# Decoder trunk on 8 cores: h and C of the first two blocks from the unshifted norm, the shift as a bias, and a new order of all queues up to step 2

## The chip, the cores and the metric

One Trainium2 chip (trn2). The kernel runs on 8 cores, each with the same program and its own data: one prompt sequence of 2,048 tokens and 16 of the 128 sample sequences with 8 tokens each, so 2,176 tokens with 1,024 features a core. The metric is the device time in microseconds (us) of the slowest core.

## The reference, cut to what matters

```python
def mixer(h, gla_state, conv_state, w_in, w_gate_up, b_gate, gla_norm_g, w_conv, w_out):
    proj = h @ w_in
    q, k, v, gz, r, bg, cg, hin = jnp.split(proj, idx, axis=-1)
    logd = jax.nn.log_sigmoid((gz @ w_gate_up + b_gate).astype(jnp.float32)) / GATE_NORM
    o, gla_new = gla_recurrence(q, k, v, logd, gla_state)     # chunks of 16, exactly causal
    o = rmsnorm(o, gla_norm_g) * jax.nn.silu(r)
    u = cg * hin
    z = sum(w_conv[j] * u_full[:, j:j + L] for j in range(CONV_K))
    out = jnp.concatenate([o, bg * z], axis=-1) @ w_out

def layer(x, c, ...):
    mod = (jax.nn.silu(c) @ w_ada + b_ada)[:, None, :]
    sh1, sc1, g1, sh2, sc2, g2 = jnp.split(mod, N_MOD, axis=-1)
    h = rmsnorm(x, norm1_g) * (1 + sc1) + sh1
    m, gla_new, conv_new = mixer(h, ...)
    x = x + g1 * m
    h = rmsnorm(x, norm2_g) * (1 + sc2) + sh2
    f = jnp.square(jax.nn.relu(h @ w_up)) @ w_down
    x = x + g2 * f
```

A final norm follows; the outputs are y of both batches and the new states.

## The kernel before, in words

Everything lies features on partitions, tokens along the row. The mixing sub-layer takes the tokens in nine blocks: eight of 256 prompt tokens and, as block 5 (`IS`), the 128 sample tokens. The channel sub-layer follows in six blocks of up to 384 tokens. Each engine has a queue written out by hand (`tensor`, `scalar`, `vector`, `gpsimd`, `sync`), and semaphores join them: a name's first letter says who counts it up (p TensorE, a ScalarE, d VectorE, q GpSimd, s a transfer). An engine works its queue strictly in order.

A block i goes this way. `sync` loads x (`xload`, 1 MB). ScalarE squares it (`nsq`, L755), GpSimd adds the eight feature tiles in three halvings (`tree`, L1445), TensorE sums over the partitions with a matrix of ones (`nss`, L321), and ScalarE makes 1/root of it with a logarithm and an exponential (`nln`, L760 and L762). VectorE multiplies x by scale and root (`nm`, L1060), GpSimd adds the shift and writes bf16 (`hadd`, L1457). On that input TensorE makes the gate's down projection (`gz`, L338), the values (`vproj`, L351) and, all on line L302 in `chunk2`, h, C, r, k and q, and B. u is C times h (L1166), z the convolution of u (L1183, with the first tap by GpSimd in `zaf`, L1478, and the two last columns kept by `tail`, L1494). The gate goes through L395, L869 and a scan (L1149); `kt_att` (L369, L374) turns k and makes the attention products, `kzc` (ScalarE, L853) copies the turned k, `kv` (L407) makes the state's products, `omm` and `ss` (L468) the output and its norm, `om` (L1219) applies it, and `outp` (L518) is the output projection. `outr` adds it to x, and `sync` stores x to DRAM; the load of x of block i + 4 waits for the stores of block i, as it takes the same place.

From step n = 2 on, a step works the front half of block n and the back half of block n - 1. In TensorE's queue the step's order is gz, v, kt_att, h, gate, kv, C, products with w_ada, omm, r, nss of block n + 1, ss, k and q, B, output. The blocks 0 and 1 stand ahead of it, written out one by one.

The vectors scale, shift and so on come from silu(c) times w_ada, twelve slices of 1 MB with 512 columns: slices 0 and 1 are the scale of the first norm, 2 and 3 its shift, 4 and 5 its gate, 6 to 11 the second sub-layer's. `mod(q)` (L315) is 32 products with 17 columns. GpSimd's queue issues w_ada, w_in, w_out, w_up and w_down; the first ten MB are w_ada[0] to [3] and w_in[0] to [5] in that order, where w_in is v, h, C, r, kq, B. `MODS` says which later slices are multiplied in which step. In block 1 the square and the tree work in the place of w_out, in all others in one buffer.

## Time and profile before

| | us |
|---|---|
| median of 3 runs | 882.43 (879.32 to 882.9) |
| the profiled execution, its own time | 878.1 |
| its span on the slowest core, core 6 | 876.5 |
| spans of the 8 cores | 866.5 to 876.5 |
| TensorE busy with products on core 6 | 793.5 (91%) |
| VectorE, ScalarE, GpSimd busy | 422.1, 319.1, 235.3 |

A profile shows one core, here the slowest. A row of the timeline is start, duration, engine, line of the kernel, operation, result and inputs with their sizes, count, and in brackets how long the engine had been idle and what released it. Rows of several equal instructions are drawn together. PE is TensorE's products, PEld its weight loads, DVE VectorE, ACT ScalarE, POOL GpSimd, SPq the queue of SyncE. All tiles are parts of one tensor `mem`, and `pb` are the eight banks of PSUM, so lines tell operations apart.

### The profile page before, as it was taken

The page shows a single profiled execution, that of the slowest core. Times are in us where ns is not written, and L with a number is a line of the kernel's source. Part 1 is how long each engine was busy: PE and PEld are TensorE (multiplying, and loading weights), DVE is VectorE, ACT ScalarE, POOL GpSimd, SP SyncE. Part 2 cuts the span into 40 slices and gives each one's busy share as a digit, 9 for nine tenths or more (in the row PEclk, how much of TensorE's full clock was granted, in tenths as well). Part 3 has the DMA queues.
Part 4 walks back from the last instruction along what each step waited for, and adds up shares of the span by engine and source line. Part 5 has one row for each costly group of instructions (what it writes and reads, how often), then busy time and mean ns, then how long its engine had stood idle before and what let it go on. Part 6 is the DMA issues. An engine that isn't in the chain of part 4 may idle for free.

```text
span 876.5 us, 16977 instructions; the slowest of 8 cores (866.5 to 876.5 us)
## 1 busy us (share of the span) xinstructions
PE 793.5 (91%) x6095; PEld 555.2 (63%) x6104; DVE 422.1 (48%) x859; ACT 319.1 (36%) x632; POOL 235.3 (27%) x253
## 2 busy tenths in 40 slices
PE   0289999799898997899999999999999999999996
PEld 0158678688686775666555656565656565666885
DVE  0646984568649574744223541453144515431522
ACT  1135450534455345442323441344135313420422
POOL 5332631443444543220321122021102020201001
PEclk9999999999999999999999999999999999999999
DMA  9999947383231415889790300030002001200101
GB/s 177 179 172 206 184 74 148 117 185 105 98 99 51 145 45 102 138 170 187 172 169 16 145 1 1 12 133 1 1 37 108 2 1 44 77 1 1 74 1 49
DMA packets 22594, 79.47 MB, mean 91 GB/s; under 512 B 1904, under 2 KB 13040, under 8 KB 15984
## 3 DMA queue, kind: packets, MB, share of 16 engines
q0 software_dynamic: 5328, 37.78, 26.1%
q1 hardware_dynamic: 17184, 40.60, 13.4%
q8 instruction: 50, 0.82, 0.4%
q14 instruction: 32, 0.26, 0.1%
HBM read 96.04 MB, written 20.12 MB: 133 GB/s over the span
## 4 chain that ended last, share of the span: by engine, by line
PE 67%; DMA 13%; DVE 7%; issue 5%; ACT 4%; POOL 3%; DVEq 0%; ACTq 0%; POOLq 0%; SPq 0%
PE pb L585 24%; PE pb L603 23%; PE pb L302 8%; PE pb L518 5%; DMA mem<-w_ada 4%; DMA mem<-w_down 4%; DMA x1d<-mem 3%; PE pb L351 3%; DMA mem<-x1d 1%; DVE mem L1060 1%; DMA mem<-xpT 1%; PE pb L338 1%; POOL mem L1503 1%; DVE mem L1149 1%; DVE mem L1183 1%
## 5 line engine op out<-in xcount | busy, mean ns | idle before, releaser
L585 PE MATMUL pb<-mem 128*128 128x384 bf16 (+1 forms) x1536 | 240.7, 319 | 0.0
L603 PE MATMUL pb<-mem 128*128 128x384 bf16 (+1 forms) x1536 | 238.8, 318 | 1.4 <-DMA mem<-w_down 1.4
L585 PEld LDWEIGHTS pb<-mem 128*128 128x128 bf16 x1536 | 150.7, 98 | 88.9 <-issue 4.1
L603 PEld LDWEIGHTS pb<-mem 128*128 128x128 bf16 x1536 | 150.5, 98 | 89.1 <-issue 4.2
L1275 DVE SCALAR_TENSOR_TENSOR mem<-pb,mem 128x384 bf16<-128x384 f32 (+1 forms) x192 | 102.1, 535 | 125.6 <-ACT mem L800 125.4
L302 PE MATMUL pb<-mem 128*128 128x256 bf16 (+1 forms) x1440 | 156.9, 269 | 2.6 <-ACT mem L860 2.1
L302 PEld LDWEIGHTS pb<-mem 128*128 128x128 bf16 x1440 | 135.0, 99 | 23.1 <-issue 8.2
L800 ACT ACTIVATE mem<-pb 128x384 f32<-128x384 f32 (+1 forms) x192 | 89.9, 471 | 137.5 <-PE pb L585 128.0
L1287 DVE SCALAR_TENSOR_TENSOR mem<-pb,mem 128x384 f32<-128x384 f32 (+1 forms) x40 | 23.6, 591 | 148.8 <-PE pb L603 148.8
L808 ACT ACTIVATE mem<-mem 128x384 f32<-128x384 f32 (+1 forms) x48 | 24.2, 504 | 172.1 <-DVE mem L1287 135.9
L1535 POOL TENSOR_TENSOR mem<-mem 128x384 f32<-128x384 f32 (+1 forms) x35 | 33.6, 961 | 140.5 <-ACT mem L808 140.5
L518 PE MATMUL pb<-mem 128*128 128x256 bf16 (+1 forms) x576 | 61.8, 267 | 4.4 <-POOL mem L1503 2.1
L518 PEld LDWEIGHTS pb<-mem 128*128 128x128 bf16 x576 | 53.2, 98 | 11.9 <-issue 6.0
L1445 POOL TENSOR_TENSOR mem<-mem 128x512 f32<-128x512 f32 (+3 forms) x27 | 37.5, 1389 | 69.3 <-ACT mem L755 66.7
L1239 DVE SCALAR_TENSOR_TENSOR mem<-pb,mem 128x256 f32<-128x256 f32 x64 | 27.7, 479 | 24.7 <-PE pb L518 24.7
L315 PE MATMUL pb<-mem 128*128 128x17 bf16 x384 | 11.0, 173 | 29.4 <-DMA mem<-w_ada 29.4
L1521 POOL TENSOR_TENSOR mem<-mem 128x384 f32<-128x384 f32 (+1 forms) x36 | 34.2, 949 | 11.9 <-ACT mem L773 9.3
L1517 POOL TENSOR_TENSOR mem<-mem 128x384 f32<-128x384 f32 (+1 forms) x6 | 5.8, 962 | 113.5 <-ACT mem L773 113.5
L1183 DVE SCALAR_TENSOR_TENSOR mem<-mem 128x256 f32<-128x256 f32 x64 | 33.2, 585 | 2.4 <-POOL mem L1478 2.4
L773 ACT ACTIVATE mem<-mem 128x384 f32<-128x384 f32 (+1 forms) x48 | 23.4, 499 | 29.6 <-POOL mem L1517 14.3
L1457 POOL TENSOR_TENSOR mem<-mem 128x1024 bf16<-128x1024 f32 x16 | 30.3, 1917 | 14.2 <-DVE mem L1044 8.3
L1531 POOL TENSOR_TENSOR mem<-mem 128x384 f32<-128x384 f32 (+1 forms) x6 | 5.9, 990 | 99.0 <-ACT mem L808 99.0
(136 smaller groups left out, 717.7 us busy)
## 6 DMA issues: line engine op xcount, KB each, us to landing
mem<-w_ada POOLq DMA_DIRECT2D x12, 1024.0 KB, 23.3
mem<-xpT SPq DMA_DIRECT2D x8, 1024.0 KB, 11.1
mem<-w_up POOLq DMA_DIRECT2D x8, 1024.0 KB, 13.6
mem<-w_down POOLq DMA_DIRECT2D x8, 1024.0 KB, 24.3
mem<-x1d SPq DMA_DIRECT2D x5, 1536.0 KB, 6.1
yT<-mem SPq DMA_DIRECT2D x10, 768.0 KB, 3.3
mem<-w_in POOLq DMA_DIRECT2D x6, 1024.0 KB, 55.4
x1d<-mem SPq DMA_DIRECT2D x10, 512.0 KB, 3.7
```

Source lines behind the costliest of these rows:

```text
L302: ins = e.matmul(pbs[bank][:, cc * T:(cc + 1) * T], lhsT=w[:, kc, (c0 + cc) * 128:(c0 + cc + 1) * 128], rhs=hTv(n, kc), start=(kc == 0), s ...
L518: return e.matmul(pbs[bank][:, cc * T:(cc + 1) * T], lhsT=wo[:, kc, j * 128:(j + 1) * 128], rhs=mixT[m % 2][:, kc, 0:T], start=(kc == 4), ...
L585: ins = e.matmul(pbs[f % 4][:, 0:T], lhsT=w[:, kc, :], rhs=h2T[b % 2][:, kc, 0:T], start=(kc == 0), stop=(kc == 7))
L603: ins = e.matmul(pbs[4 + g % 3][:, 0:T], lhsT=w[:, k, :], rhs=aT[:, k, 0:T], start=(k == 0), stop=(k == 31))
L800: e.activation(out=rl[f % 2][:, 0:T], in_=pbs[f % 4][:, 0:T], func=AF.Relu).then_inc(sem("a_rl"), 1)
L1183: e.scalar_tensor_tensor(out=za, in0=up_[:, cc, j:j + 256], scalar=w, in1=za, op0=ALU.mult, op1=ALU.add).then_inc(sem("d_z"), 1)
L1239: ins = e.scalar_tensor_tensor(out=x, in0=pbs[bank][:, cc * T:(cc + 1) * T], scalar=modT[:, 2, j, 0:1], in1=x, op0=ALU.mult, op1=ALU.add)
L1275: e.scalar_tensor_tensor(out=aT[:, f, 0:T], in0=pbs[f % 4][:, 0:T], scalar=0.0, in1=rl[f % 2][:, 0:T], op0=ALU.max, op1=ALU.mult).then_inc ...
L1445: e.tensor_tensor(out=fl(xo, w * T), in0=fl(xo, w * T), in1=fl(xo + 4 * w * T, w * T), op=ALU.add).then_inc(sem("q_tr" if q < 2 else "q_tr ...
L1457: e.tensor_tensor(out=hTb[i % 2][:, 4 * half:4 * half + 4, :], in0=xt[:, 4 * half:4 * half + 4, :], in1=V(modT[:, 1, 4 * half, 0:1], [[17, ...
L1521: e.tensor_tensor(out=nacc[:, 0:T], in0=nacc[:, 0:T], in1=nt[(i + 1) % 2][:, 0:T], op=ALU.add).then_inc(sem("q_add2"), 1)
L1535: e.tensor_tensor(out=naccf[:, 0:T], in0=naccf[:, 0:T], in1=rl[(i + 1) % 2][:, 0:T], op=ALU.add).then_inc(sem("q_addf"), 1)
```

## The change

**The norm in two parts.** For blocks 0 and 1 VectorE multiplies x by 1/root alone (`xn`, two instructions), and ScalarE multiplies by the scale and writes bf16 (`hcast`, 8 passes). The projections h and C take this unshifted input. Once shift is there, ScalarE (`hshift`, features 0 to 3) and VectorE (`hs`, features 4 to 7) write the input with scale and shift over it for gz, v, r, kq and B.

**The shift as a bias.** `shift_products` multiplies the weights of h and C by the shift, 64 products with one column; `hbias` adds the h part on ScalarE (4 passes a block), and `u` adds the C part inside its product (`scalar_tensor_tensor`, two a half in place of one `tensor_tensor`).

**The queues.** w_in[1] and [2] are issued ahead of w_ada[2] and [3]. x2 is requested when w_ada[3] has landed (before: w_in[3]), x3 with w_in[5] as before. TensorE's, ScalarE's, VectorE's and GpSimd's lists up to step 2 are in new order; h, the gate and the scan of block 1 have buffers of their own. w_ada[6] is issued after k of block 1, and the slices are multiplied as 2, 3 and 3 in steps 2, 3 and 4 (before 3, 3 and 2). In step 2 the first half of B stands ahead of the output of block 0. In step 3 the square of block 4 stands behind the gate's exponentials and `tree(4)` behind `tail(3)`. For block 2, `hadd` takes features 4 to 7 and `hshift` features 0 to 3. The rest of each step is as it was.

```diff
-MODS = {2: (4, 5, 6), 3: (7, 8, 9), 4: (10, 11)}
+MODS = {2: (4, 5), 3: (6, 7, 8), 4: (9, 10, 11)}
...
             def gz(n):
-                e.wait_ge(sem("q_h"), 2 * n + 2)
+                if n < 2:
+                    e.wait_ge(sem("d_hs"), n + 1)
+                else:
+                    e.wait_ge(sem("q_h"), 2 * n - 2)
+                if n < 3:
+                    e.wait_ge(sem("a_hu"), 3 + n)
                 if n == 0:
                     e.wait_ge(sem("d_mod"), 4)
-                if n == 0:
                     e.wait_ge(sem("d_wgz"), 2)
                 elif n == 1:
-                    e.wait_ge(sem("a_el"), 2)
...
+            def shift_products():
+                e.wait_ge(sem("d_bias"), 1)
+                for j in range(8):
+                    w, cc = (wh, j) if j < 4 else (wc_, j - 4)
+                    for kc in range(8):
+                        ins = e.matmul(pbs[5][:, j:j + 1], lhsT=w[:, kc, cc * 128:(cc + 1) * 128], rhs=shb[:, kc:kc + 1], start=(kc == 0),
+                                       stop=(kc == 7))
+                ins.then_inc(sem("p_bias"), 1)
...
             e.wait_ge(sem("d_sil"), 1)
             mod(0, 4)
+            nss(0, 0)
             mod(1, 5)
-            nss(0, 0)
-            nss(1, 3)
-            mod(2, 6)
-            mod(3, 7)
-            e.wait_ge(sem("s_c1"), 16)
-            gz(0)
-            vproj(0)
             hproj(0, 0)
+            nss(1, 1)
             hproj(0, 1)
-            gate(0)
-            gz(1)
-            vproj(1)
             cproj(0, 0)
             cproj(0, 1)
             hproj(1, 0)
             hproj(1, 1)
+            mod(2, 4)
+            cproj(1, 0)
+            cproj(1, 1)
+            mod(3, 5)
+            shift_products()
+            gz(0)
+            vproj(0)
+            gz(1)
+            gate(0)
+            vproj(1)
             rproj(0, 0)
             rproj(0, 1)
-            cproj(1, 0)
-            cproj(1, 1)
-            kqproj(0, 0)
-            kqproj(0, 1)
-            kt_att(0)
             gate(1)
             rproj(1, 0)
             rproj(1, 1)
+            nss(2, 5, 256)
+            kqproj(0, 0)
+            kqproj(0, 1)
+            kqproj(1, 0)
+            kqproj(1, 1)
+            kt_att(0)
+            bproj(0, 0)
             kv(0)
-            bproj(0, 0)
             bproj(0, 1)
-            e.wait_ge(sem("a_el"), 4)
-            nss(2, 4)
             omm(0)
             ss(0, 1)
-            kqproj(1, 0)
-            kqproj(1, 1)
             bproj(1, 0)
             bproj(1, 1)
             for n in range(2, NB + 1):
@@ -724,9 +765,9 @@
                     kqproj(n, 1)
                     if sm:
...
+                    bproj(n, 0)
                     if n == 2:
                         outp(0, 1)
-                    bproj(n, 0)
...
+                    wait_pos(e, "q_h", 2 * i - 4)
+                if i == 2:
+                    e.wait_ge(sem("d_hs"), 1)
+                    e.wait_ge(sem("a_hu"), 3)
+                if i == 3:
+                    e.wait_ge(sem("a_hu"), 5)
...
+            def hcast(n):
+                e.wait_ge(sem("d_nm"), n + 1)
+                if n == 0:
+                    e.wait_ge(sem("d_vec"), 1)
+                for kc in range(8):
+                    ins = e.activation(out=hTb[n][:, kc, :], in_=fl(xtp(n) + 1024 * kc, 256), func=AF.Copy, scale=modT[:, 0, kc, 0:1])
+                ins.then_inc(sem("a_hu"), 1)
+
+            def hshift(n):
+                if n < 2:
+                    e.wait_ge(sem("d_mod"), 4)
+                    e.wait_ge(sem("p_C"), 2 * n + 2)
+                else:
+                    e.wait_ge(sem("d_nm"), 3)
+                    e.wait_ge(sem("p_B"), 2)
+                for kc in range(4):
+                    x = fl(xtp(n) + 1024 * kc, 256)
+                    if n < 2:
+                        ins = e.activation(out=hTb[n][:, kc, :], in_=x, func=AF.Identity, scale=modT[:, 0, kc, 0:1], bias=modT[:, 1, kc, 0:1])
+                    else:
+                        ins = e.activation(out=hTb[n % 2][:, kc, :], in_=x, func=AF.Identity, bias=modT[:, 1, kc, 0:1])
+                ins.then_inc(sem("a_hu"), 1)
+
+            def hbias(n):
+                e.wait_ge(sem("d_bias"), 2)
+                e.wait_ge(sem("a_h"), 2 * n + 2)
+                for i in range(2):
+                    for cc in (2 * i, 2 * i + 1):
+                        h = fl(hinp(n) + cc * 1024, 256)
+                        ins = e.activation(out=h, in_=h, func=AF.Identity, bias=bias_t[:, cc:cc + 1])
+                    ins.then_inc(sem("a_hb"), 1)
+
             def hc(n):
...
+            nln(0, 0)
             nsq(1)
-            nln(0, 0)
-            nln(1, 3)
+            hcast(0)
+            nln(1, 1)
+            hcast(1)
+            hc(0)
+            hc(1)
+            hshift(0)
+            hbias(0)
             gzc(0)
+            hshift(1)
+            hbias(1)
             vc(0)
-            hc(0)
             elc(0)
-            eqc(0)
             gzc(1)
             vc(1)
-            hc(1)
+            nsq(2)
+            eqc(0)
+            elc(1)
             erc(0, 0)
             erc(0, 1)
-            nsq(2)
+            nln(2, 5, 256)
+            eqc(1)
+            erc(1, 0)
+            erc(1, 1)
             kzc(0)
-            elc(1)
-            erc(1, 0)
-            eqc(1)
-            erc(1, 1)
...
-                    if n + 1 < NB:
+                    if n + 1 < NB and n != 3:
                         nsq(n + 1)
...
+                    if n == 3:
+                        nsq(n + 1)
                     eqc(n)
...
+            def xn(i):
+                xt = r3(fl(xtp(i), 2048), 8)
+                e.wait_ge(sem("a_nrs"), i + 1)
+                e.tensor_tensor(out=xt[:, 1:8, :], in0=xsl[i][:, 1:8, :], in1=V(xt[:, 0, 0:1], [[0, 7], [1, 256]]), op=ALU.mult).then_inc(sem("d_t"), 1)
+                e.wait_ge(sem("d_t"), i + 1)
+                e.tensor_tensor(out=xt[:, 0, :], in0=xsl[i][:, 0, :], in1=xt[:, 0, :], op=ALU.mult).then_inc(sem("d_nm"), 1)
+
+            def hs(i):
+                e.wait_ge(sem("d_mod"), 4)
+                e.wait_ge(sem("p_C"), 2 * i + 2)
+                for kc in range(4, 8):
+                    ins = e.tensor_scalar(out=hTb[i][:, kc, :], in0=fl(xtp(i) + 1024 * kc, 256), scalar1=modT[:, 0, kc, 0:1],
+                                          scalar2=modT[:, 1, kc, 0:1], op0=ALU.mult, op1=ALU.add)
+                ins.then_inc(sem("d_hs"), 1)
+
...
+                if n < 2:
+                    e.wait_ge(sem("a_hb"), 2 * n + i + 1)
+                    for q in range(2):
+                        ins = e.scalar_tensor_tensor(out=up_[:, 2 * i + q, 2:258], in0=ps[:, q, :], scalar=bias_t[:, 4 + 2 * i + q:5 + 2 * i + q],
+                                                     in1=hin[:, q, :], op0=ALU.add, op1=ALU.mult)
+                    ins.then_inc(sem("d_u"), 1)
...
             modv(0, 4)
+            xn(0)
             modv(1, 5)
             modscale(0, VN1, 2)
-            nm(0)
-            nm(1)
             spread_wgz()
-            modv(2, 6)
-            modv(3, 7)
+            xn(1)
             gate_weights()
+            modv(2, 4)
+            modv(3, 5)
+            shift_bf()
+            hs(0)
+            bias_copy()
+            hs(1)
+            u(0, 0)
+            u(0, 1)
             gzs(0)
+            z(0)
+            u(1, 0)
+            u(1, 1)
             scan(0)
             gzs(1)
-            u(0, 0)
-            u(0, 1)
-            z(0)
+            scan(1)
             srf(0, 0)
             srf(0, 1)
-            u(1, 0)
-            u(1, 1)
+            nm(2, range(7, 3, -1))
             qf(0)
             kf(0)
+            srf(1, 0)
+            nm(2, range(3, -1, -1))
+            srf(1, 1)
             att(0, 0)
             att(0, 1)
-            scan(1)
             S(0, 0)
             S(0, 1)
-            srf(1, 0)
-            srf(1, 1)
+            qf(1)
+            kf(1)
             yc(0, 0)
             yc(0, 1)
-            nm(2)
             om(0, 0)
             om(0, 1)
-            qf(1)
-            kf(1)
             z(1)
...
             ada(0)
             ada(1)
             e.dma_start(out=wgz.rearrange("p a b -> p (a b)"), in_=w_gz).then_inc(sem("s_w6"), 16)
+            for g in (1, 2):
+                e.dma_start(out=fl(W0 + g * 8192, 4096, BF16), in_=w_in[g]).then_inc(sem("s_w%d" % g), 16)
             ada(2)
             ada(3)
-            for g in range(6):
+            for g in (0, 3, 4, 5):
...
             tree(0)
             tree(1)
-            hadd(0)
-            hadd(1)
-            ada(4)
-            ada(5)
-            e.wait_ge(sem("q_h"), 4)
-            e.dma_start(out=fl(WO0, 4096, BF16), in_=w_out[0]).then_inc(sem("s_wo"), 16)
-            e.dma_start(out=fl(WO0 + 8192, 4096, BF16), in_=w_out[1]).then_inc(sem("s_wo"), 16)
-            ada(6)
             zaf(0, 0)
             zaf(0, 1)
             tail(0)
+            ada(4)
+            ada(5)
+            e.wait_ge(sem("a_hu"), 4)
+            e.wait_ge(sem("d_hs"), 2)
+            e.dma_start(out=fl(WO0, 4096, BF16), in_=w_out[0]).then_inc(sem("s_wo"), 16)
             tree(2)
+            e.wait_ge(sem("d_u"), 4)
+            e.dma_start(out=fl(WO0 + 8192, 4096, BF16), in_=w_out[1]).then_inc(sem("s_wo"), 16)
             SP_(0, 0)
             SP_(0, 1)
+            hadd(2)
+            e.wait_ge(sem("d_k"), 2)
+            ada(6)
             zaf(1, 0)
             zaf(1, 1)
-            hadd(2)
             ogm(0, 0)
             ogm(0, 1)
             tail(1)
...
-                if n + 1 < NB:
+                if n + 1 < NB and n != 3:
...
+                if n == 3:
+                    tree(n + 1)
                 for q in MODS.get(n + 1, ()):
-                    e.wait_ge(sem("p_mod"), q - 2)
-                    ada(q)
+                    if q > 6:
+                        e.wait_ge(sem("p_mod"), q - 2)
+                        ada(q)
...
-                    e.wait_ge(sem("s_w%d" % (2 * i - 1)), 16)
+                    e.wait_ge(sem("s_ad3" if i == 2 else "s_w5"), 16)
```

Places in the queues, with what each instruction waits for.

TensorE at the start of the program, before, from the first slice of w_ada to the first values (L315 is `mod`, L321 `nss`, L338 `gz`, L351 `vproj`):

```order
L315 MATMUL pb<-mem 128x17 x64
L321 MATMUL pb<-mem 128x256 x2
L315 MATMUL pb<-mem 128x17 x64
L338 MATMUL pb<-mem 128x256 x8
L351 MATMUL pb<-mem 128x512 x16
L302 MATMUL pb<-mem 128x256 x32
```

And now (L341 is `mod`, L347 `nss`, L328 all of h and C, L461 the shift products, L368 `gz`, L385 `vproj`):

```order
L341 MATMUL pb<-mem 128x17 x32
L347 MATMUL pb<-mem 128x256
L341 MATMUL pb<-mem 128x17 x32
L328 MATMUL pb<-mem 128x256 x16
L347 MATMUL pb<-mem 128x256
L328 MATMUL pb<-mem 128x256 x80
L341 MATMUL pb<-mem 128x17 x32
L328 MATMUL pb<-mem 128x256 x32
L341 MATMUL pb<-mem 128x17 x32
L461 MATMUL pb<-mem 128x1 x64
L368 MATMUL pb<-mem 128x256 x8
L385 MATMUL pb<-mem 128x512 x16
```

Between slices 1 and 2 now stand h and C of block 0 and h of block 1, and C of block 1 between slices 2 and 3; the gate's projection and the values have moved behind all of them.

GpSimd in step 3, before: the tree of block 4, the state, the first tap of z, the tail, two slices of w_ada:

```order
L1445 TENSOR_TENSOR mem<-mem 128x1024 [waits a_nsq]
L1445 TENSOR_TENSOR mem<-mem 128x512 [waits q_tr]
L1445 TENSOR_TENSOR mem<-mem 128x256 [waits q_tr]
L1468 TENSOR_TENSOR mem<-mem 128x256 [waits d_S,a_eq] x2
L1478 TENSOR_TENSOR mem<-mem 128x512 [waits d_u,d_yc,q_tail]
L1478 TENSOR_TENSOR mem<-mem 128x512 [waits d_u,q_tail]
L1494 COPY mem<-mem 128x4x2 [waits d_z,q_za]
L1538 DMA mem<-w_ada 128x4096 [waits p_mod] x2
```

And now (L1595 is the state, L1605 `zaf`, L1621 `tail`, L1569 `tree`):

```order
L1595 TENSOR_TENSOR mem<-mem 128x256 [waits d_S,a_eq] x2
L1605 TENSOR_TENSOR mem<-mem 128x512 [waits d_u,d_yc,q_tail]
L1605 TENSOR_TENSOR mem<-mem 128x512 [waits d_u,q_tail]
L1621 COPY mem<-mem 128x4x2 [waits d_z,q_za]
L1569 TENSOR_TENSOR mem<-mem 128x1024 [waits a_nsq]
L1569 TENSOR_TENSOR mem<-mem 128x512 [waits q_tr]
L1569 TENSOR_TENSOR mem<-mem 128x256 [waits q_tr]
L1665 DMA mem<-w_ada 128x4096 [waits p_mod] x3
```

The tree has moved from the front of the step to behind the tail, which waits for z of block 3.

ScalarE in step 3, before: the gate's copy, the square of block 4, the values, `kzc`, the copies of h, the gate's exponentials and logarithm, and the first use of the scan:

```order
L833 ACTIVATE mem<-pb 128x256 [waits p_gz,p_gate]
L755 ACTIVATE mem<-mem 128x2048 [waits s_x4,q_h]
L842 ACTIVATE mem<-pb 128x512 [waits p_v,p_o]
L842 ACTIVATE mem<-pb 128x512 [waits p_v]
L853 ACTIVATE mem<-pb 128x4x64 [waits p_kt,p_KV]
L853 ACTIVATE mem<-pb 128x4x64
L860 ACTIVATE mem<-pb 128x512 [waits d_u,p_h]
L860 ACTIVATE mem<-pb 128x512 [waits p_h]
L869 ACTIVATE mem<-pb,mem 128x256 [waits p_gate,d_k]
L869 ACTIVATE mem<-pb,mem 128x256
L872 ACTIVATE mem<-mem 128x512 [waits a_el]
L878 ACTIVATE mem<-mem 128x512 [waits d_scan,d_q]
```

And now (L879 the copy, L888 the values, L899 `kzc`, L939 h, L949 and L952 the gate, L801 the square, L959 the scan's first use):

```order
L879 ACTIVATE mem<-pb 128x256 [waits p_gz,p_gate]
L888 ACTIVATE mem<-pb 128x512 [waits p_v,p_o]
L888 ACTIVATE mem<-pb 128x512 [waits p_v]
L899 ACTIVATE mem<-pb 128x4x64 [waits p_kt,p_KV]
L899 ACTIVATE mem<-pb 128x4x64
L939 ACTIVATE mem<-pb 128x512 [waits d_u,p_h]
L939 ACTIVATE mem<-pb 128x512 [waits p_h]
L949 ACTIVATE mem<-pb,mem 128x256 [waits p_gate,d_k]
L949 ACTIVATE mem<-pb,mem 128x256
L952 ACTIVATE mem<-mem 128x512 [waits a_el]
L801 ACTIVATE mem<-mem 128x2048 [waits s_x4,q_h]
L959 ACTIVATE mem<-mem 128x512 [waits d_scan,d_q]
```

The square with its wait for x4 has moved from ahead of the values and `kzc` to behind the gate.

## Rows read from the trace of the kernel before

**Rows 1.** Spans of the cores.

```profile
core 1: 866.5 us, clock 0.989
...
core 3: 874.8 us, clock 0.990
...
core 6: 876.5 us, clock 0.990
```

**Rows 2.** Windows of core 6; columns: window, length, busy per engine, PEclk, DMA share, GB/s.

```profile
26.00:45.00 19.00, 4.95 (x100) 3.73 (x97) 14.34 (x26) 3.67 (x5) 8.42 (x6) 1.00 1.01 170
45.19:106.60 61.41, 56.46 (x435) 42.94 (x439) 41.62 (x72) 28.54 (x51) 24.00 (x23) 1.00 1.01 188
```

**Rows 3.** TensorE's waits on core 6, 0 to 200 us, then one of core 3.

```profile
PE pb L315 <- DMA mem<-w_ada: 29.4, 3, 16.2
...
PE pb L407 <- ACT mem L853: 5.0, 1, 5.0
...
PE pb L518 <- DVE mem L1219: 1.8, 2, 1.2
...
PE pb L407 <- ACT mem L853: 1.5, 1, 1.5
```

**Rows 4.** Timeline of core 6, the head.

```profile
18.36 4.60 POOL L1445 TENSOR_TENSOR mem<-mem 128x1024 f32<-128x1024 f32 x3 [8.27 <-ACT mem L755]
...
25.85 1.00 PE L315 MATMUL pb<-mem 128*128 128x17 bf16 x32 [8.66 <-DMA mem<-w_ada]
...
28.03 4.61 POOL L1445 TENSOR_TENSOR mem<-mem 128x1024 f32<-128x1024 f32 x3 [5.07 <-ACT mem L755]
...
35.16 3.26 DVE L1060 SCALAR_TENSOR_TENSOR mem<-mem 128x256 f32<-128x256 f32 x8 [0.26 <-ACT mem L762]
...
39.41 1.00 PE L315 MATMUL pb<-mem 128*128 128x17 bf16 x32 [4.59 <-DMA mem<-w_ada]
...
40.89 7.75 POOL L1457 TENSOR_TENSOR mem<-mem 128x1024 bf16<-128x1024 f32 x4 [8.26 <-DVE mem L1044]
41.05 2.02 DVE L1078 TENSOR_TENSOR mem<-mem 128x256 f32<-128x256 f32 x1
...
45.19 1.87 PE L338 MATMUL pb<-mem 128*128 128x256 bf16 x8 [4.78 <-POOL mem L1457]
```

**Rows 5.** Timeline of core 6, blocks 0 and 1.

```profile
56.52 0.83 ACT L869 ACTIVATE mem<-pb,mem 128x256 f32<-128x256 f32 x2
...
64.08 15.99 SPq L1679 DMA_DIRECT2D mem<-xpT  x2
...
78.44 1.91 ACT L755 ACTIVATE mem<-mem 128x2048 f32<-128x2048 f32 x1 [3.67 <-DMA mem<-xpT]
```

**Rows 6.** Timeline of core 6, the start of step 2.

```profile
106.60 3.65 PE L302 MATMUL pb<-mem 128*128 128x256 bf16 x32 [0.52 <-DVE mem L1226]
...
111.80 0.43 DVE L1121 TENSOR_TENSOR mem<-mem 128x256 bf16<-128x256 f32 x1
```

**Rows 7.** Timeline of core 6, step 3.

```profile
156.94 1.91 ACT L755 ACTIVATE mem<-mem 128x2048 f32<-128x2048 f32 x1 [8.58 <-DMA mem<-xpT]
...
160.65 1.01 PE L407 MATMUL pb<-mem 128*128 128x128 bf16 x8 [5.01 <-ACT mem L853]
...
161.45 4.64 PE L302 MATMUL pb<-mem 128*128 128x256 bf16 x32
```

**Rows 8.** Window of TensorE on core 6 behind that wait.

```profile
160.60:161.60 1.00, 0.95 (x9) 0.50 0.61 233
```

**Rows 9.** Timeline of core 6, step 4.

```profile
198.10 3.66 PE L302 MATMUL pb<-mem 128*128 128x256 bf16 x32
...
201.59 1.77 PE L315 MATMUL pb<-mem 128*128 128x17 bf16 x64
...
207.59 0.39 PE L321 MATMUL pb<-mem 128*128 128x128 f32 x2
...
209.38 0.19 POOL L1494 COPY mem<-mem 128x8 f32<-128x8 f32 x1 [3.53 <-DVE mem L1183]
```

175 lines of the change are left out of this document (103 added, 72 removed).

## The prediction

> **What bounds the kernel now.** I read the spans of the cores first. The time is that of the slowest core, and the cores are up to 10 us apart: 866.5 us on core 1, 874.8 on core 3, 876.5 on core 6, which the page shows [rows 1]. Then the busy time by window. Between 26 and 45 us TensorE works 4.95 us of 19.00 while the core's DMA engines are fully busy; from 45.19 to 106.60 us, blocks 0 and 1, it works 56.46 of 61.41 us [rows 2]. So the head is a DMA-fed stretch in which TensorE mostly waits, and after it TensorE is the bound. TensorE's waits say what for: 29.4 us on slices of w_ada, 5.0 us once on L407 for ScalarE's L853, 1.8 us on L518 for VectorE's L1219 [rows 3]. A microsecond is won only by filling the head, or by taking away one of these later waits; a new TensorE wait costs in full.
>
> The timeline of the head gives the arrivals [rows 4]. w_ada[1] is there at 25.85 us and w_ada[3] at 39.41, so one MB of GpSimd's queue takes 6.8 us. The first projection starts at 45.19, behind 7.75 us of shift additions on GpSimd (L1457), which need both scale and shift.
>
> **Part 1, the head.** h and C no longer need the shift, and their weights stand third and fourth in the queue instead of w_ada[2] and [3]. That puts w_in[1] at 32.6 us and w_in[2] at 39.4. x2 is requested before when w_in[3] has landed, at 64.08 us [rows 5]. Four MB from 39.41 to 64.08 are 6.2 us each, so now w_ada[2] lands at 45.6 and w_ada[3] at 51.7. Then x2 is requested beside w_in[0]. Before, the second x load of that pair went out at 79.6 (64.08 plus 15.99, less the issue itself), when w_in[5] was there; so beside an x load one MB takes 7.8 us, and w_in[0] lands at 59.5 us.
>
> Is the input ready at 32.6? The tree of block 0 ends at 22.96 us, and its sum now goes to TensorE at once. Sum, logarithm and exponential took 32.64 (end of the second tree, from 28.03 and 4.61) to 35.16, where the multiplications began, 2.5 us [rows 4], so the root is there at 25.5. The multiplication by it is 2,048 elements a partition; eight of 256 took 3.26 us, so at most that: 28.8. The scale comes at about the same time. Eight casts on ScalarE at 0.42 us (0.83 for two of that size [rows 5]) end at 32.3. So h starts at 32.6, 12.6 us before the old start.
>
> Now what is put back. TensorE's work up to h of block 2 was 56.46 us. Added in this stretch: w_ada[2] and [3], 1.0 us each by the row at 39.41, which lay in the waits of the head; the sum for block 1, 1.2 us at most by its place ahead of the warm work; 64 products with one column for the bias, bounded below by nothing and above by two such slices, and I take those 2.0, as the weight loads are as many. That is 61.7 us: without a wait h(2) would start at 94.3 instead of 106.60 [rows 6]. But waits come in. First, block 1 is normalised only after h(0) has begun: its sum at 37.3 (h's first half at the slow pace of 8 products in 1.87 us at 45.19 [rows 4], 3.7 us, and the sum behind it), root 38.7, multiplication 41.5, casts 44.9, ScalarE's copy of h(0) 45.5, while C(0) ends at 43.2: 2.3 us. Second, shift and its cast ahead of the bias products: 0.6. Third, w_in[0]: h(1) 45.5 to 49.2, the slices and C(1) to 54.9, bias products and gz(0) from 55.5 to 58.5, so the value products wait 1.0. Fourth, the tail. The two blocks had 4.95 us of waits before, all on chains through ScalarE and VectorE (the last is 0.52 us on VectorE, ahead of h(2) [rows 6]), and those chains stay; they get denser, so I keep 3.5. Together 7.4: h(2) at 101.7, **a gain of 4.9 us**. The ends: with the tail's waits gone 8.4, with three microseconds more in them 1.9. The slow first stretch is paid in both kernels.
>
> L1457's 7.75 us on GpSimd are gone for these blocks; half of each block's shift and h's bias fall to ScalarE, which gets 16 casts, 8 shifts and 8 bias passes up to there, 32 at 0.42, 13.4 us more; it was busy 28.54 of 61.41 us [rows 2], so it fits, but with TensorE behind it at h(1) and at block 0's k and q.
>
> One rule weighs here. L1078, an operation of VectorE with two SBUF inputs, took 2.02 us while GpSimd's additions ran, against 0.43 for L1121, of the same size [rows 4, 6]. The new scale and multiplication run from 25.5 to 28.8 and GpSimd's second tree starts at 28.03. The Trainium skill (SBUF — State Buffer, "SBUF: two separate sides") says that such an operation and a GpSimd one that reads SBUF exclude each other for a whole instruction; the trace agrees. By the rule the scale could wait for the tree's first addition, 2 us or so, and h(0) would start at 34.6. I add nothing: the 1.0 us wait for w_in[0] lies behind it and takes up half, and the other half is inside the ends.
>
> A second: by the row x2 and two MB of weights shared 15.5 us and x2 took 14.4 (64.08 to 78.44). The Trainium skill (DMA: Bandwidth & Descriptors, "Queues, rings and completion order") says that each DMA engine goes round-robin between rows of queues by packet; with equal halves one MB of weights beside x2 would be there at 61 to 62 us, and the gain would be 2 us smaller. The row decides, as it has the same pair.
>
> **Part 2, step 2.** B's first half of block 2 is put between q/k and the output of block 0. The two L518 waits of 1.8 us [rows 3] are for VectorE's product L1219; 16 products more ahead (1.8 us, from 32 in 3.66 [rows 6]) cover them: **1.8 us gained**, at least 1.2, unless B waits itself. Two slices of w_ada instead of three are about 1 us less here, and step 4 has it back: nothing. w_ada[6] now waits for k of block 1 and lands in a queue that has slack to step 3: nothing.
>
> **Part 3, step 3, the x4 wait.** Core 6's ScalarE waits 8.58 us for x4 ahead of its square, TensorE idles 5.01 us for the kz copies behind it [rows 7], and then runs slowly: granted clock 0.50, 1.2 GHz, in 160.6 to 161.6 [rows 8]; L407 and C took 1.01 and 4.64 us, where C takes 3.66 at the full 2.4 GHz [rows 9]. With half of L407's time lost at most, that is 1.4 us. The square now stands behind the gate. x4's request follows the stores of x0, which now have two slices ahead instead of three and come 6 us sooner, so it lands well before 151. **5.0 + 1.4 us gained on core 6; core 3 has only 1.5** [rows 3, 7].
>
> **Part 4, step 3, the new wait.** tree(4) is now behind tail(3) on GpSimd, and tail(3) waits for all of z(3), while TensorE's nss(4) waits for tree(4) and ss(2), k, q, B and output are queued behind it. Step 4 of core 6 shows the places [rows 9]. C ends at 201.76; the tail's copy is done at 209.57, 7.8 later, so a tree behind it ends 7.8 + 4.6 = 12.4 us after C. TensorE came to nss at 207.59, 5.8 after C; with 96 instead of 64 products of w_ada 6.7 (64 took 1.77 us). So **TensorE idles 5.7 us in every core**, and by the 5.01 us gap runs slowly after: another 1.4. **Cost 7.1 us.** Ends: 4.9 (VectorE's z a little sooner, no slow clock) and 8.5 (z as much later again as the slow clock costs). The rest of step 3 hangs on the same sum through nm(4) and moves as a whole.
>
> **The sum** per core: -4.9 - 1.8 + 7.1 = +0.4 us for all, less the x4 wait. Core 6: 876.5 + 0.4 - 6.4 = 870.5. Core 3: 874.8 + 0.4 - 1.5 = 873.7, now the slowest: -2.8 us. The profiled execution took 878.1 us, 4.3 below the median of 882.43; the others probably have a longer x4 wait in their slowest core, which goes as well, so between -2.8 and -6.0: I take -4, **878.5 us**. A measurement of this kernel tells about 0.5%, 4.4 us, from no change, and this is just inside.
>
> **Rivals.**
> *The reorder pays in full (0.40, below 878).* Either the tail's waits in part 1 vanish, or tree(4) is in time. For it: the x4 wait differs by core, 5.0 and 1.5 us [rows 3], so it may be what the runs differ by, and it goes everywhere. The head's gain at its upper end gives -7.5, 875 us; in place of that no nss(4) wait -11, 871. Against it: the order of L1494 and L1445 on GpSimd, and the tail's copy that starts 1.8 us after TensorE is at nss [rows 9].
> *ScalarE becomes the bound before step 2 (0.12, slower).* 32 added passes stand in one queue with the roots, copies and gates. If they and the waits between them take 4 to 5 us beyond TensorE's own path (from 0.14 us more per pass on, or one wait in front of gzc(0), which holds gate, scan and q), part 1 is worth nothing; then -1.8 + 7.1 = +5.3, and with a short x4 wait in the slowest core before, 887. Against it: ScalarE was idle half the time.
> *x4 still comes late (0.05; inside no change).* The square then holds eqc(3) and the tree more: core 6 stays near 877.
>
> **How the numbers follow.** My sum has 0.43 and leaves 0.01 of it to the faster side and 0.02 to the slower. So faster by over 0.5% is 0.40 + 0.01 = 0.41, slower 0.12 + 0.02 = 0.14, and within 0.5% 0.40 + 0.05 = 0.45. The range, 869.5 to 886.5, takes in the full pay below and most of the ScalarE case above; the sum's own range, with the ends of parts 1 and 4, is 874 to 883.
>
> **What the profile of the changed kernel would show.** h's first product at 32 to 35 us; value products at 59 to 62; h(2) at 100 to 104 against 106.60; no L518 wait on om in step 2; no L407 wait; one wait of 5 to 6.5 us of TensorE for GpSimd's tree at nss(4), with the clock at 0.50 behind it. Wrong if that wait is absent (then 870), or if h(2) is not before 106 (then 883 and more).

## The result and the profile after

The changed kernel takes 879.88 us (median of 18 executions, 876.81 at the lowest), the kernel before beside it 881.24; the ratio is 0.9981, with an interval of 0.9972 to 0.9989. By the ratio that is 1.7 us less; forecast were about 4. In one execution of each kernel a die ran tens of us late; all ratios leave such executions out.

The profiled execution took 877.24 us, before 878.1. Its cores, as [rows 1]:

```profile
core 1: 868.0 us, clock 0.988
...
core 3: 875.3 us, clock 0.983
core 4: 874.7 us, clock 0.986
...
core 6: 870.9 us, clock 0.988
core 7: 875.6 us, clock 0.985
```

The slowest core is 0.9 us faster, but the mean of the eight spans rose from 871.4 to 872.2. One execution moves that mean by a microsecond or so: over 16 and 10 executions of the third series below it is 871.7 before and 870.4 with the change. Either way it hardly moved, so something large was won and lost again. Windows of core 7, as [rows 2]:

```profile
26.00:45.00 19.00, 10.45 (x98) 8.30 (x98) 10.43 (x15) 9.10 (x20) 4.40 (x3) 1.00 1.03 167
45.00:106.00 61.00, 55.14 (x522) 41.81 (x523) 41.16 (x87) 37.15 (x73) 20.18 (x22) 0.94 1.02 185
```

The head did what it should: TensorE works 10.45 us where it worked 4.95, and ScalarE is busy 37.15 us of 61. Its timeline, as [rows 4, 6]:

```profile
34.18 3.57 PE L328 MATMUL pb<-mem 128*128 128x256 bf16 x16 [6.21 <-DMA mem<-w_in]
...
45.98 3.65 PE L328 MATMUL pb<-mem 128*128 128x256 bf16 x32 [1.00 <-ACT mem L939]
...
55.49 1.74 PE L461 MATMUL pb<-mem 128*128 128x1 bf16 x64 [0.76 <-DVE mem L1179]
...
60.92 5.62 PE L385 MATMUL pb<-mem 128*128 128x512 bf16 x16 [1.88 <-DMA mem<-w_in]
...
103.85 3.65 PE L328 MATMUL pb<-mem 128*128 128x256 bf16 x32 [0.99 <-DVE mem L1345]
```

TensorE's waits from 0 to 200 us, as [rows 3]: no wait for ScalarE's k copies is left, none of note for L1338's product, and L347 (nss) has 11.2 us.

```profile
PE pb L341 <- DMA mem<-w_ada: 18.8, 2, 16.8
PE pb L347 <- POOL mem L1569: 11.2, 3, 5.9
PE pb L328 <- DMA mem<-w_in: 7.6, 2, 6.2
PE pb L385 <- DMA mem<-w_in: 1.9, 1, 1.9
```

Of the 11.2, 5.9 lie at nss(0), inside the DMA-fed head, and 5.1 in step 3. That place on GpSimd, ScalarE and TensorE, as [rows 7, 9] (rows of three timelines), and TensorE's window behind it, as [rows 8]:

```profile
161.26 0.19 POOL L1621 COPY mem<-mem 128x8 f32<-128x8 f32 x1 [3.25 <-DVE mem L1302]
161.41 4.61 POOL L1569 TENSOR_TENSOR mem<-mem 128x1024 f32<-128x1024 f32 x3
...
152.18 1.89 ACT L801 ACTIVATE mem<-mem 128x2048 f32<-128x2048 f32 x1
...
166.16 1.19 PE L347 MATMUL pb<-mem 128*128 128x256 f32 x2 [5.08 <-POOL mem L1569]
167.15 3.62 PE L510 MATMUL pb<-mem 128*128 128x512 f32 x4
170.56 7.28 PE L328 MATMUL pb<-mem 128*128 128x256 bf16 x64
```

```profile
166.10:171.00 4.90, 4.83 (x9) 2.33 (x10) 2.46 (x7) 3.21 (x6) 1.51 (x3) 0.52 0.50 84
```

The square no longer waits, but its tree starts behind tail(3), and nss(4) stands 5.07 to 5.09 us in all eight cores, followed by 5 us at a granted clock of 0.52, almost all at 1.2 GHz.

**Where the time went.** Since the slowest core is another one in each execution, I compare means of the eight cores at the first gz product of a block (us):

| | block 2 | block 3 | block 4 | block 8 | end | block 8 to end |
|---|---|---|---|---|---|---|
| before | 101.56 | 147.93 | 186.60 | 323.43 | 871.36 | 547.93 |
| change | 97.23 | 140.99 | 184.23 | 321.34 | 872.19 | 550.85 |
| e1 | 96.15 | 139.92 | 177.65 | 315.72 | 866.58 | 550.85 |
| e2 | 97.07 | 140.84 | 176.85 | 313.97 | 863.42 | 549.46 |

Each row is one profiled execution. The change has 6.9 us at block 3, 2.4 at block 4, and loses 2.9 more behind block 8, where the code is the same. There the DMA engines are busy with w_up and w_down, the weights of the channel sub-layer (MLP for short). Core 7's waits from 340 to 470 us:

```profile
PE pb L560 <- POOL mem L1630: 3.2, 1, 3.2
PE pb L403 <- DVE mem L1358: 2.6, 1, 2.6
PE pb L645 <- DMA mem<-w_down: 2.5, 2, 1.5
PE pb L603 <- POOL mem L1648: 2.3, 1, 2.3
```

The first, third and fourth all wait for transfers in the end: L1630 stands behind GpSimd's issue of w_up[7], which waits for block 7's store; L1648 sums what the second read of x brings.

### The profile page after: what moved, and what is told of

Its sections match the earlier page's. It is cut to its first block, busy times and chain, and to the rows that moved or that the text cites. A ratio compares the mean times of both kernels' runs of the same rounds, so it can differ in the third digit from the quotient of the medians.

```text
span 875.6 us, 17172 instructions; the slowest of 8 cores (868.0 to 875.6 us)
## 1 busy us (share of the span) xinstructions
PE 796.1 (91%) x6168; PEld 557.1 (64%) x6168; DVE 416.2 (48%) x861; ACT 334.4 (38%) x668; POOL 225.2 (26%) x249
## 4 chain that ended last, share of the span: by engine, by line
PE 64%; DMA 12%; DVE 7%; issue 6%; ACT 5%; POOL 4%; DVEq 0%; another core or an unknown queue 0%; ACTq 0%; POOLq 0%; SPq 0%
PE pb L645 23%; PE pb L627 21%; PE pb L328 7%; PE pb L560 5%; DMA x1d<-mem 4%; DMA mem<-w_in 3%; DMA mem<-w_down 3%; PE pb L385 3%; POOL mem L1569 1%; DMA mem<-x1d 1%; POOL mem L1630 1%; PE pb L368 1%; DVE mem L1302 1%; PE pb L341 1%; DVE mem L1163 1%
## 5 line engine op out<-in xcount | busy, mean ns | idle before, releaser
L328 PE MATMUL pb<-mem 128*128 128x256 bf16 (+1 forms) x1440 | 159.6, 270 | 12.4 <-DMA mem<-w_in 7.6
L328 PEld LDWEIGHTS pb<-mem 128*128 128x128 bf16 x1440 | 135.1, 99 | 34.6 <-issue 18.7
L1662 POOL TENSOR_TENSOR mem<-mem 128x384 f32<-128x384 f32 (+1 forms) x35 | 33.6, 961 | 140.5 <-ACT mem L854 140.5
L560 PE MATMUL pb<-mem 128*128 128x256 bf16 (+1 forms) x576 | 63.4, 270 | 6.5 <-POOL mem L1630 5.7
L1569 POOL TENSOR_TENSOR mem<-mem 128x512 f32<-128x512 f32 (+3 forms) x27 | 37.4, 1386 | 43.9 <-ACT mem L801 41.4
L1648 POOL TENSOR_TENSOR mem<-mem 128x384 f32<-128x384 f32 (+1 forms) x36 | 34.2, 950 | 12.4 <-ACT mem L819 9.8
L1644 POOL TENSOR_TENSOR mem<-mem 128x384 f32<-128x384 f32 (+1 forms) x6 | 5.8, 962 | 113.5 <-ACT mem L819 113.5
L385 PE MATMUL pb<-mem 128*128 128x512 bf16 x136 | 32.8, 396 | 1.9 <-DMA mem<-w_in 1.9
L1630 POOL TENSOR_TENSOR mem<-mem 128x512 bf16<-128x512 f32 x17 | 21.7, 1298 | 39.0 <-DVE mem L1338 39.0
L833 ACT ACTIVATE mem<-mem 128x384 bf16<-128x384 f32 (+1 forms) x48 | 26.0, 575 | 14.5 <-DVE mem L1380 14.3
```

The costliest lines, as they stand in the source:

```text
L328: ins = e.matmul(pbs[bank][:, cc * T:(cc + 1) * T], lhsT=w[:, kc, (c0 + cc) * 128:(c0 + cc + 1) * 128], rhs=hTv(n, kc), start=(kc == 0), s ...
L385: ins = e.matmul(pbs[VBK(n) + k][:, :], lhsT=hTb[n % 2][:, kc, k * 128:(k + 1) * 128], rhs=wv[:, kc, :], start=(kc == 0), stop=(kc == 7))
L560: return e.matmul(pbs[bank][:, cc * T:(cc + 1) * T], lhsT=wo[:, kc, j * 128:(j + 1) * 128], rhs=mixT[m % 2][:, kc, 0:T], start=(kc == 4), ...
L1569: e.tensor_tensor(out=fl(xo, w * T), in0=fl(xo, w * T), in1=fl(xo + 4 * w * T, w * T), op=ALU.add).then_inc(sem("q_tr" if q < 2 else "q_tr ...
L1630: e.tensor_tensor(out=mixT[m % 2][:, 0:4, k * 128:(k + 1) * 128], in0=r3(og[k], 4), in1=r3(fl(SR + (m % 2) * 4096, 4 * T), 4)[:, :, k * 12 ...
L1648: e.tensor_tensor(out=nacc[:, 0:T], in0=nacc[:, 0:T], in1=nt[(i + 1) % 2][:, 0:T], op=ALU.add).then_inc(sem("q_add2"), 1)
```

## The experiments

Theory: the gain of head and step 2 is real and is lost at nss(4). Rival: the MLP's weights set the end, whatever comes before. The first four ran on one chip, e5 to e8 in a second series on another, e9 to e12 in a third on the first chip, each beside the kernel before. A time is the median; the ratio is to the kernel before of the same series, so ratios are what compares between series.

**e1: the tree earlier.** In GpSimd's step:

```diff
                     for k in range(nk(m)):
                         SP_(m, k)
+                    if n == 3:
+                        tree(n + 1)
...
-                if n == 3:
-                    tree(n + 1)
```

> The change with one edit: in step 3 GpSimd's tree of block 4 stands between the state products and the first products of zaf(3), and no longer behind tail(3). My theory (the gain of head and step 2 is lost at the wait for this tree): TensorE comes to nss(4) at about 161 us and finds the sum there (square done at 154.1, tree 4.6 us more), the 5.08 us wait is gone in all 8 cores, the clock stays high behind it (nss 0.6, ss 2.0 instead of 1.19 and 3.62), and block 4 begins 6 to 7.5 us sooner than in the change; zaf(3) is 2.7 us later, z of block 3 with it, and is not waited for. If that reaches the end: 872 to 875 us, 5 to 7 under the change. Rival (the end is set by the weights of the MLP in steps 8 and 9): block 4 begins as much sooner, but TensorE then waits longer between 385 and 465 us for GpSimd and w_down, and the time is within 2 us of the change.

872.14 us, 0.9929 (0.9915 to 0.9944). Core 0:

```profile
160.83 0.60 PE L347 MATMUL pb<-mem 128*128 128x256 f32 x2
...
173.88 4.31 PE L560 MATMUL pb<-mem 128*128 128x256 bf16 x38 [0.98 <-POOL mem L1630]
```

No core waits at nss(4), and block 4 begins 6.6 us sooner than in the change (1.1 of it was there at block 3 already). In return TensorE waits in every core 0.8 us for ScalarE's logarithm (L806) behind nss(4) and 0.98 us for L1630 at 172 to 174 us. The gain reaches the end.

**e2: step 3 as before.** Both moves of step 3 are taken back, the rest of the change stays:

```diff
-                    if n + 1 < NB and n != 3:
+                    if n + 1 < NB:
                         nsq(n + 1)
...
-                    if n == 3:
-                        nsq(n + 1)
...
-                if n + 1 < NB and n != 3:
+                if n + 1 < NB:
                     tree(n + 1)
...
-                if n == 3:
-                    tree(n + 1)
```

> The change with step 3 as before: square of block 4 behind gzc(3) on ScalarE and its tree at the head of GpSimd's step. My theory: x4 is requested at 139.6 and lands some 6.0 us later, 145.6, while the square would stand at 143.0, so ScalarE waits about 2.5 us, the kz copies come at about 149.5 and TensorE waits for them 0 to 1 us; no wait at nss(4); block 4 begins 5 to 7.5 us sooner than in the change, and the time is 872 to 875. Rival A (the move of the square was needed, the ScalarE wait comes back as before): 3 to 5 us at the k transposes and a slow clock behind them, time as the change. Rival B (MLP weights set the end): block 4 sooner, end within 2 us of the change.

870.15 us, 0.9906 (0.9889 to 0.9923). Core 6 of e2, the slowest, on ScalarE and on TensorE:

```profile
147.67 1.91 ACT L801 ACTIVATE mem<-mem 128x2048 f32<-128x2048 f32 x1 [4.84 <-DMA mem<-xpT]
...
151.36 0.61 PE L443 MATMUL pb<-mem 128*128 128x128 bf16 x8 [1.23 <-ACT mem L899]
...
162.10 0.60 PE L347 MATMUL pb<-mem 128*128 128x256 f32 x2
162.53 1.98 PE L510 MATMUL pb<-mem 128*128 128x512 f32 x4
164.34 7.15 PE L328 MATMUL pb<-mem 128*128 128x256 bf16 x64
```

ScalarE still waits for x4, 0.7 to 4.8 us in seven cores, but TensorE only in two, 0.7 and 1.2 us, in place of up to 5.0 [rows 7]. Head and step 2 had all but cured that wait, because on core 6 x4 is asked for at 139.6 us and lands by 147.7, against 148.8 and 156.9 before: 9.2 us sooner, where the step begins 5.5 us sooner. The move of square and tree was hardly needed.

**e3: step 3 alone,** the two moves in the kernel before (the diff of e2 the other way round).

> The kernel before with the step 3 edit alone (square of block 4 behind elc(3), its tree behind tail(3)). My theory: the ScalarE wait at the k transposes (0 to 5.0 us by core) goes, and in its place every core waits about 4.2 us at nss(4), a little less than the change, as only the tree's place is new and step 3 has the same 96 products; slow clock behind it, another 2; cores without a ScalarE wait lose 6 to 7 us, core by core, and the slowest core 0 to 3 us: 881 to 887 us. Rival (the wait at nss(4) comes only from the denser step 3 of the change): no wait at nss(4), and the time falls by 2 to 5 us.

898.06 us, 1.0227 (1.0212 to 1.0241): far above the 881 to 887 expected. The wait is there, 5.08 us in every core, and step 3 took 43.6 us on cores 2, 3, 6 and 7, against 35.75 on core 1 of the kernel before, where TensorE has no wait behind x4: 7.8 us. On cores 0, 1, 4 and 5 the slow clock behind the wait ended too, but 2.5 to 5 us later, at 180.6 to 180.8 us, the granted clock fell again, to 0.81. Windows of core 0, then of core 2:

```profile
178.30:180.70 2.40, 2.40 (x25) 2.15 (x23) 1.42 (x3) 0.63 (x1) 0.00 (x0) 1.00 1.06 181
181.00:342.00 161.00, 156.33 (x1335) 123.04 (x1338) 100.66 (x223) 66.88 (x124) 67.70 (x67) 0.81 0.28 84
343.00:350.00 7.00, 6.95 (x52) 4.74 (x52) 3.22 (x9) 1.60 (x4) 1.18 (x3) 1.00 0.44 150
```

```profile
181.00:342.00 161.00, 151.70 (x1472) 124.36 (x1469) 106.27 (x237) 69.62 (x132) 72.83 (x74) 0.97 0.32 97
```

The stretch is not a mix of the two levels: the trace has one unbroken level of 0.81 for 162 us, though TensorE is hardly idle, and then the full clock. Those cores ended at 891.2 to 897.1 us, the others at 874.3 to 885.3.

**e4: the order of step 2 undone.**

```diff
+                    if n == 2:
+                        outp(0, 1)
                     bproj(n, 0)
-                    if n == 2:
-                        outp(0, 1)
```

> The change with the order of step 2 undone: the output of block 0's second part ahead of B's first half. My theory: the 1.8 us of waits on L1338's product are back, block 3 begins 1.2 to 1.8 us later, and block 4 as well, since everything in step 3 hangs on it; time 1 to 2 us above the change. Rival (waits in this stretch are swallowed by the later wait at nss(4) or by the MLP's weights): the waits are back and the time is the same within 0.5 us.

894.09 us: in six of eight executions one to three pairs of cores were at a mean clock of 0.95 to 0.96, the mark of the long stretch (in e3 0.954 to 0.961 on these cores), so there is no ratio. In the profiled one these are cores 0 to 3. From block 2 to block 3 all cores need 45.5 us, the change 43.8, so the order is worth 1.8 us; the waits of core 4 on TensorE:

```profile
124.13 0.60 PE L560 MATMUL pb<-mem 128*128 128x256 bf16 x4 [1.23 <-DVE mem L1338]
125.32 5.84 PE L560 MATMUL pb<-mem 128*128 128x256 bf16 x52 [0.60 <-DVE mem L1338]
```

Cores 4 to 7 end 1.5 us later on the mean than in the change (873.98 against 872.48), but in another execution of the change (e11) they end at 870.88, so this tells little.

**e5: that order in e2,** so without the wait at nss(4).

> The last kernel but one with step 3 as before (e2) and the order of step 2 undone as well (output of block 0's second part ahead of B). It tells what starts the long stretch at a granted clock of 0.81 that pairs of cores showed in e3 and e4 from the nss(4) wait at 165 to 172 us on to about 340 us. Theory: the 5.08 us wait of TensorE is what it starts from; without that wait no core shows 0.81, and the kernel is 1.0 to 1.8 us above e2 (ratio to before 0.992 to 0.993). Rival: the order of step 2 brings the stretch about, whatever comes behind: cores at 0.81 again, 885 us or more.

871.90 us, 0.9938 (0.9919 to 0.9957). No core shows the stretch in any of the four executions, and block 2 to 3 takes 45.7 us, 2.0 more than in e2. So the order of step 2 alone does not bring the stretch about; with the wait at nss(4) it came in six of eight executions. That wait is neither enough nor the only way in: none of the 30 executions of the change has the mark, and one of the 53 of the kernel before, which has no wait at nss(4) but up to 5.0 us for the k copies, has it (896.09 us in the third series, cores 6 and 7 at 0.957 and 0.960).

**e6: bias products twice** in e2.

```diff
-                for j in range(8):
+                for j in (*range(8), *range(8)):
```

> e2 with the 64 products of one column of the shift bias computed twice over (the second set gives the same numbers). They took 1.74 to 1.77 us. Theory: on cores where TensorE then waits for w_in[0] (1.9 us on core 7 of the change) the second set costs nothing up to the value products; on the others block 1 and 2 begin 1.7 us later; block 2 begins 0.5 to 1.7 us later than in e2 on the mean over the cores, and the time rises by as much. Rival A (bias products are hidden behind the w_in[0] wait in every core): no core later, 0. Rival B (chains through ScalarE set block 2): 0 as well, with a longer wait for nothing else than ScalarE between 60 and 95 us.

869.59 us, 0.9915 (0.9898 to 0.9932). Block 2 begins at 98.06 on the mean, 1.0 us behind e2, for 1.7 us more of products. But the same kernel as e2 begins it at 97.07 in one profile and at 96.49 in another (e10 below), and the ratio is that of e2 within its interval. So how much of the products is hidden is not shown.

**e7: x2 behind w_in[0]** in e2.

```diff
-                    e.wait_ge(sem("s_ad3" if i == 2 else "s_w5"), 16)
+                    e.wait_ge(sem("s_w0" if i == 2 else "s_w5"), 16)
```

> e2 with x2 requested when w_in[0] has landed, not when w_ada[3] has (SyncE's wait is for that weight's semaphore). Theory: w_in[0] shares the DMA engines with nothing, lands about 58.5 us instead of 59.9 to 61.4, TensorE's wait ahead of the value products goes, and the first value slice runs at full clock; x2 lands some 6 us later, still ahead of the square of block 2 at 71 to 72 us or a little behind it; block 2 begins 0 to 1.5 us sooner. Rival: x2 comes behind the place of its square, ScalarE waits 2 to 6 us there with the decays and the sigmoids of blocks 0 and 1 queued behind, TensorE waits for them between 72 and 90 us, and the kernel is 1 to 4 us slower than e2.

873.05 us, 0.9952 (0.9935 to 0.9969): the rival. Core 0, ScalarE and then TensorE:

```profile
73.16 1.91 ACT L801 ACTIVATE mem<-mem 128x2048 f32<-128x2048 f32 x1 [3.92 <-DMA mem<-xpT]
...
79.99 1.19 PE L347 MATMUL pb<-mem 128*128 128x256 f32 x2 [4.24 <-POOL mem L1567]
```

The wait for w_in[0] is gone, and TensorE waits 4.24 us for block 2's tree: block 2 begins 3.7 us later on the mean. The change's place for x2 was the better one.

**e8: the gate product ahead of the uploads** in e2: ogm(8, k) stands before GpSimd's wait for the store of block 7.

```diff
                     if n == 9:
+                        for k in range(nk(m)):
+                            ogm(m, k)
                         e.wait_ge(sem("s_st7"), ST(7))
...
-                    if G:
+                    if n < 9:
                         for k in range(nk(m)):
                             ogm(m, k)
```

> e2 with GpSimd's two gate products of block 8 (output times gate) ahead of its wait for the store of block 7, behind which the last w_up slice and three w_down slices are issued. In e2 the product's inputs are there at 380 to 381 us and GpSimd multiplies only at 383.7, behind the issue at 381.5; TensorE waits 0.8 to 2.5 us for it. Theory: that wait goes in all cores, w_up[7] and w_down[0..2] are issued at most 2.5 us later, and the time falls by 0.5 to 2 us against e2 (868 to 869.5). Rival (the MLP's weights set the end, this wait only covers part of it): the wait goes and comes back in front of the MLP's down products (w_down, or GpSimd's sum behind x's second read), time within 0.4 us of e2.

868.59 us, 0.9910 (0.9887 to 0.9933): as e2. Core 0's waits from 340 to 470 us in e2, and then in e8:

```profile
PE pb L603 <- POOL mem L1646: 2.8, 1, 2.8
PE pb L403 <- DVE mem L1356: 2.6, 1, 2.6
PE pb L560 <- POOL mem L1628: 2.0, 1, 2.0
```

```profile
PE pb L603 <- POOL mem L1646: 5.9, 1, 5.9
PE pb L403 <- DVE mem L1356: 2.6, 1, 2.6
```

One wait gone, 3.1 us more in the next. Block 8's x was stored and asked for again 5.9 us sooner (401.8 against 407.7), but this read then took 14.2 us instead of 9.9.

**e9: w_down[2] behind that read** in e8 (issued with w_down[3..7]).

> e8 with one MB less in front of the second read of x: w_down[2] is issued with w_down[3..7], behind that read. In e8 the read of x for token block 1 was asked for at 401.8 us on core 0 and took 14.2 us, against 9.9 in e2, and TensorE waits 3.7 to 5.9 us for the sum built from it. Theory (MLP weights on the DMA engines set this stretch): the read lands 3 to 6 us sooner, the wait for GpSimd's sum shrinks to 0 to 2 us, w_down[2], needed at about 423, lands in time or up to 3 us late; the time falls by 0 to 3 us against e8. Rival (the bytes are only carried round: what one transfer gains the next loses): a wait for w_down takes its place, same time as e8 within 0.5 us or up to 4 us slower.

870.79 us, 0.9912 (0.9895 to 0.9928). The read took 8.4 us on core 0 and the wait for its sum went, and w_down took its place:

```profile
PE pb L645 <- DMA mem<-w_down: 6.3, 3, 4.6
```

The bytes are only carried round, as the rival had it.

**e10 and e11: e2 and the change again,** in one series.

> e2 once more, beside the change itself on the same chip. Theory: 0.990 to 0.992 of the kernel before, and 6 to 8 us under the change. Rival (e2's first series was a lucky one): within 4 us of the change.

> The change itself, as it stands, beside e2, e9 and e12 on the same chip: 0.997 to 0.999 of the kernel before, the 5.08 us wait at nss(4) in all 8 cores, no core at 0.81 for long.

e2: 867.23 us, 0.9884 (0.9865 to 0.9903). The change: 877.22 us, 0.9985 (0.9973 to 0.9997), with the 5.08 us wait at nss(4) in every core again. The two moves of step 3 cost 10.0 us, more than the 6 to 8 expected; 6.8 of them are there at block 4 (182.97 against 176.17 on the mean of these two profiles).

**e12: e2 with the square of block 4 behind the k copies.**

```diff
-                    if n + 1 < NB:
+                    if n + 1 < NB and n != 3:
                         nsq(n + 1)
...
+                if n == 3:
+                    nsq(n + 1)
```

> e2 with the square of block 4 behind ScalarE's value copies and the zero-padded k copies, still ahead of the h copies, its tree at the head of GpSimd's step. In e2 ScalarE waits 0.7 to 4.8 us for x4 with those copies queued behind, and TensorE 0.7 and 1.2 us for the k copies on cores 2 and 6. Theory: ScalarE no longer waits for x4 (it lands at 141 to 147.7 us, the square would stand at about 147.2), TensorE's waits at the k products go, the tree ends at about 154, long before nss(4) at 161; blocks 4 and on begin 0.5 to 1.7 us sooner on the slowest cores and nothing changes on the others; 0 to 1.5 us under e2. Rival (the tree at the head now holds up the state products behind it, and kv of block 2 waits for them): a new wait of 1 to 3 us at about 157 us and a slower kernel than e2.

869.88 us, 0.9906 (0.9890 to 0.9922). Neither theory alone: TensorE waits for no k copy, but the square now comes late also in the cores whose x4 was early (147.37 on core 4; 141.82 on core 1 of e2), and with it tree, zaf(3) and the gate product: every core waits 0.8 to 1.0 us for L1630 at 171 to 174 us. Block 4 begins at 177.60, later than in e2, which stays the best version.

**What happens behind block 8.** Ten profiled executions bear on this (all but e3 and e4, with the long stretch, and e8 and e9, which change this code). In their 40 pairs of neighbours (0 and 1, 2 and 3, ...) the time from block 8 to the end depends on how far apart the two reach block 8: with 3.5 us or more between them it is 545.8 to 547.5 us (mean of the pair), with less than 1 us 549.2 to 552.4; the correlation is -0.87, and -0.77 with each execution's own mean taken out. The core that comes later has the longer rest, by 3.6 us on the mean. In the kernel before, whose cores waited 0 to 5.0 us for x4, neighbours are 1.5 to 4.8 us apart; in the change 0.5 to 2.6. The difference has a place: from the first product with w_up to the end of the first token block's work with w_down, while those weights load, pairs in step need 101.2 us on the mean and pairs 3.5 us apart 97.2; ahead of it and behind it both need the same within 0.1 to 0.3 us. That neighbours in step slow each other's transfers is what this suggests. No run holds two neighbours apart, so it is not shown.

## Why the prediction was right and where it failed

- **Head: first product at 32.6, h(2) at 101.7, 4.9 us gained.** Measured 33.4 to 35.3, and h(2) at 103.4 on the mean against 107.1: 3.8. The stretch from one to the other was 69.7 us on core 7 against 69.1. The start missed, by 1.6 us on core 7: root at 26.06 for 25.5, w_in[1] not before 33.9. The waits in it were 7.1 us against 7.4, but behind the one for w_in[0] the first value products ran slowly, 5.62 us for 3.62, at a granted clock of 0.63; that term was not in the sum.
- **The bias products** took 1.74 us (2.0 forecast).
- **VectorE and GpSimd: "I add nothing".** On cores 3, 4 and 7 the scale (L1139, 0.30 us) stood ahead of the second tree or began with it, and h waited for w_in[1] alone. On the other five cores the tree began first. There the scale took 1.0 to 2.4 us, on core 1 the end of the multiplication (L1147) 2.53 us for 0.42 as well, and h waited for the casts behind them: it began 0.5 to 2.1 us later than w_in[1] allowed. This is the clash that the Trainium skill (SBUF — State Buffer, "SBUF: two separate sides") describes, and this trace agrees. Core 0:

```profile
28.31 4.90 POOL L1569 TENSOR_TENSOR mem<-mem 128x1024 f32<-128x1024 f32 x3 [4.78 <-ACT mem L801]
...
28.85 2.10 DVE L1139 SCALAR_TENSOR_TENSOR mem<-mem 128x136 f32<-128x136 f32 x1
...
31.05 3.30 ACT L906 ACTIVATE mem<-mem 128x256 bf16<-128x256 f32 x8 [2.88 <-DVE mem L1139]
...
34.49 1.87 PE L328 MATMUL pb<-mem 128*128 128x256 bf16 x8 [7.36 <-ACT mem L906]
```

  At h(2) nothing of it is left: these five cores come there at 103.1 on the mean, the other three at 103.8. So leaving it out of the sum did no harm, as the prediction argued, but the start of h does move by it.
- **x2 beside w_in[0].** By the row w_in[0] was to come 7.8 us behind the request of x2, at 59.5. TensorE waited for it on seven cores, until 59.9 to 61.4, but x2 was asked for at 52.7 to 53.4, not at 51.7: the distance is 6.9 to 8.0 us. x2 itself took 14.4 to 15.4 us, by the row 14.4. So the row held, and the late arrival comes from the start. Equal halves do not fit: two MB at 6.2 us each would have taken 12.4 us, past 64 and not 61 to 62 as the prediction has it. By the Trainium skill (DMA: Bandwidth & Descriptors, "Queues, rings and completion order") each DMA engine takes turns between the rows of queues by packet. Turns by packet are not halves of the bytes: here two MB of weights came beside the one of x2.
- **Step 2, 1.8 us:** 1.8 by e4 and 2.0 by e5, as forecast. The step as a whole is 2.6 us shorter; the rest is about what one slice of w_ada less is worth, which the sum left out because step 4 has it back.
- **The x4 wait, 6.4 us on core 6.** Core 6 took 42.2 us for step 3 before, core 1 without a wait 35.75: 6.4. The size was right, the credit was not: e2 shows that most of it goes without the move of the square, by the earlier request.
- **The new wait, 7.1 us** (5.7 and 1.4). Measured 5.08, and step 3 took 43.2 us against 35.75: 7.5. Confirmed by e1 and e2. The slow clock behind it cost 2.2 us at nss and ss alone, where 1.4 were forecast.
- **The sum, -4.** For a core without a wait for x4 it gave +0.4 us. Up to block 8 the means give -4.3 -2.6 +7.5 +0.3 = +0.9. The step that failed is the silent one behind it: that everything after step 4 moves as a whole. The mean core took 2.9 us longer there, in the second profile of the change (e11) 2.3; 2.5 and 2.0 of it lie in the stretch in which w_up and w_down load. The size is uncertain, as the two profiles of e2's kernel differ by 2.4 us there. With the x4 wait of the slowest core taken out, 3.6 us were left at block 8 (325.4 on core 6 to 321.8 on core 7) and 0.9 at the end.
- **The base was one execution.** Core 6 ended at 870.9 (870.5 forecast) and core 3 at 875.3 (873.7), but that is luck: core 4, whose step 3 took 42.1 us before, should by the same sum have ended near 868 and ended at 874.7. In 31 executions of the later series core 6 of the kernel before ended anywhere from 864.9 to 878.3. The median of the kernel before was 881.24 beside the change, not 882.43; against that base 878.5 would have been 2.7 us less, not 4.
- **The rivals.** The reorder does not pay in full, ScalarE is no bound (37.15 us of 61), and x4 is not late. The case that was not there: the gain passes, and the stretch in which the MLP's weights load takes part of it.

## What to carry to other kernels

Before an operation is moved away from a wait, see whether the rest of the change already makes the data early: here the move cost ten microseconds and saved about one. A work item behind a chain of another engine (tree behind tail) is late in every core, where a late transfer is late in a few. And a mean over the cores at a few landmarks tells more than the slowest core, which changes from run to run.

## What the runs showed of the hardware beyond what was expected

- One 5.08 us wait of TensorE is followed by 5 us at a mean granted clock of 0.52 (the change in its profile). In e3 and e4, with nearly the same instructions, a few us at the full clock follow, and then 162 us at an unbroken granted clock of 0.81, neither 1.2 nor 2.4 GHz, on pairs of neighbours (e3: by the mean clocks in all six executions; e4: in six of eight). Against the other cores it is worth 13 us at the end in e3 and 15 in e4. What decides stays open; without the wait at nss(4) (e1, e2, e5) no profile shows it, and by the mean clocks one execution of the kernel before had it.
- Neighbouring cores that reach block 8 within 1 us of each other need some 4 us more for the rest than those 3.5 us or more apart (551.0 against 546.9 on the mean of 15 and of 6 pairs), all of it while w_up and w_down load.
- A 1.5 MB read beside the weights took 8.4, 9.9 or 14.2 us on core 0 of e9, e2 and e8; when it was asked for, one transfer of weights was about to land, one was in flight, or two were.
